# First token tile awaited chunk by chunk, and low parts moved ahead of the sigmoid's product in the first gated unit

### Which function is being tuned?

```python
xn = rmsnorm(h, norm_g[i, 0])
if i < N_A_LAYERS:
    y, buf = short_conv(xn, w_in[i], w_conv[i], w_out[i], conv_bufs[i])   # starts with xn @ w_in
...
h = h + rmsnorm(swiglu(rmsnorm(h, norm_g[i, 2]), w_gate[i], w_up[i], w_down[i]), norm_g[i, 3])

def swiglu(x, w_gate, w_up, w_down):
    return (jax.nn.silu(x @ w_gate) * (x @ w_up)) @ w_down
```

### What was edited?

First, ScalarE counts each of the first seven chunks of the first tile on the semaphore `t_hi`, which is used nowhere else that early, and TensorE and VectorE wait for the chunk that they read next; later waits on `t_hi` are raised by seven. The first tile's eighth chunk and the other tiles are awaited as before. Second, in the first gate unit of each layer VectorE makes the next unit's R11 low part before it takes F1 from PSUM, and multiplies by the first sigmoid only behind the next unit's F2 low part.

```diff
+        X_HIGHS = C - 1
...
                 for c in range(C):
                     ins = A(xs_hi[:, c, t0:t0 + n], h[:, c, t0:t0 + n], ACT.Copy, scale=vecT[:, c, ROW_G:ROW_G + 1])
+                    if t == 0 and c < X_HIGHS:
+                        ins.then_inc(t_hi, 1)
                 ins.then_inc(xs_hi_ready, 1)
...
                 dve.wait_ge(tr_dve, 3 * t + 3)
-                dve.wait_ge(xs_hi_ready, XS0["in"] + t + 1)
+                if t:
+                    dve.wait_ge(xs_hi_ready, XS0["in"] + t + 1)
                 for c in range(C):
+                    if t == 0 and c < X_HIGHS:
+                        dve.wait_ge(t_hi, c + 1)
+                    elif t == 0:
+                        dve.wait_ge(xs_hi_ready, XS0["in"] + 1)
...
-                    dve.wait_ge(t_hi, 8 * layer + k)
+                    dve.wait_ge(t_hi, X_HIGHS + 8 * layer + k)
...
                     dve.wait_ge(part_taken, PARTS * U + 3)
+                    if first:
+                        form_low(U + 1, R11)
                     gate_part(U, 1, F1, s3)
                     part(U, F1, s2, s2)
-                    gate_act(G, 0)
-                    form_low(U + 1, R11)
+                    if not first:
+                        gate_act(G, 0)
+                        form_low(U + 1, R11)
                     gate_part(U, 2, R22, s3)
                     form_low(U + 1, F2)
+                    if first:
+                        gate_act(G, 0)
                     dve.wait_ge(part_taken, PARTS * U + 5)
                     gate_part(U, 3, F4, s2)
                     gate_act(G, 1)
...
                 for c in range(C):
+                    if u == 0 and t == 0 and c < X_HIGHS:
+                        pe.wait_ge(t_hi, c + 1)
+                    elif u == 0:
+                        pe.wait_ge(xs_hi_ready, XS0["in"] + t + 1)
                     wh, wl = weights(u, slice(c * P, (c + 1) * P))
...
             for t in range(NT):
-                pe.wait_ge(xs_hi_ready, XS0["in"] + t + 1)
                 start_high(0, t)
```

More of the change, by code:

```diff
@@ L934, in gate_ready @@
                     G_TT(quarter(q), quarter(q), rb_half(q), ALU.mult).then_inc(g_ready, 1)
-                pool.wait_ge(t_hi, 8 * layer + 2)
+                pool.wait_ge(t_hi, X_HIGHS + 8 * layer + 2)
                 token_sum(t3_low, t3_low, t3_high, ALU.subtract)
-                pool.wait_ge(t_hi, 8 * layer + 3)
+                pool.wait_ge(t_hi, X_HIGHS + 8 * layer + 3)
                 pool.wait_ge(t_sum, 3 * layer + 1)
@@ L2274, in t4_split @@
                     cs = slice(2 * half, 2 * half + 2)
-                    dve.wait_ge(t_hi, 8 * layer + 7 + half)
+                    dve.wait_ge(t_hi, X_HIGHS + 8 * layer + 7 + half)
                     TT(t4_lo[:, cs, :], t4_low[:, cs, :], t4_hi[:, cs, :].bitcast(F32), ALU.subtract).then_inc(t_lo, 1)
@@ L2280, in t4_first @@
                     dve.wait_ge(acc_ready, NT * (b0 + 8))
-                    dve.wait_ge(t_hi, 8 * layer + 4)
+                    dve.wait_ge(t_hi, X_HIGHS + 8 * layer + 4)
                     for c in range(2 * half, 2 * half + 2):
```

### Where does the old version spend its time?

One profiled execution on the slowest core, in us unless ns is written; L12 is line 12 of the kernel. 1 busy time (PEld: TensorE's weight loads), 2 busy tenths in 40 slices (PEclk: granted clock), 3 DMA queues, 4 the chain that ended last, 5 costly groups with the idle time before them and its releaser, 6 DMA issues.

```text
span 3007.3 us, 52194 instructions
## 1 busy us (share of the span) xinstructions
PE 2955.0 (98%) x20865; PEld 2828.0 (94%) x20865; DVE 1908.4 (63%) x2721; ACT 1010.7 (34%) x1713; POOL 786.6 (26%) x662
## 2 busy tenths in 40 slices
PE   8999999999999999999999999999999999999999
PEld 8999999999999999999977887669999999999998
DVE  5444277877787777453336776652877787767772
ACT  4111253322231116332235564443532222211262
POOL 1000004676650001000014651210056667300111
PEclk9999999999999999999999999999999999999999
DMA  3111112212232221123257966962212221322212
GB/s 111 43 42 48 44 50 65 87 62 83 73 124 87 87 94 43 43 102 110 95 156 171 211 138 225 394 237 102 72 50 79 80 86 62 120 102 87 74 48 74
DMA packets 248164, 305.53 MB, mean 102 GB/s; under 512 B 20853, under 2 KB 185717, under 8 KB 247682
## 3 DMA queue, kind: packets, MB, share of 16 engines
q1 hardware_dynamic: 223922, 222.59, 23.2%
q0 software_dynamic: 24016, 79.77, 8.7%
HBM read 238.47 MB, written 47.07 MB: 95 GB/s over the span
## 4 chain that ended last, share of the span: by engine, by line
PE 80%; DVE 5%; issue 2%; ACT 2%; DMA 0%; POOL 0%; DVEq 0%; ACTq 0%
PE psum L2865 20%; PE psum L2867 20%; PE psum L2866 20%; PE psum L2891 2%; PE psum L3502 2%; PE psum L3477 2%; PE psum L2885 2%; PE psum L2886 2%; PE psum L3462 1%; PE psum L3567 1%; PE psum L3463 1%; PE psum L3626 1%; PE psum L3430 1%; PE psum L3432 1%; PE psum L3431 1%
## 5 line engine op out<-in xcount | busy, mean ns | idle before, releaser
L2865 PE MATMUL psum<-xs_hi,form_high 128*128 128x272 f32 x1152 | 332.6, 289 | 2.5 <-DVE form_low L2256 1.5
L1175 ACT ACTIVATE w_hi<-raw 128x1024 fp32r<-128x1024 f32 x118 | 125.0, 1059 | 618.3 <-DMA raw<-in_w_down 300.8
L2867 PE MATMUL psum<-xs_hi,form_low 128*128 128x272 f32 x1152 | 332.4, 289 | 0.0
L2866 PE MATMUL psum<-xs_lo,form_high 128*128 128x272 f32 x1152 | 331.9, 288 | 0.0
L2867 PE MATMUL psum<-hid_hi,w_lo 128*128 128x384 f32 (+1 forms) x1008 | 330.3, 328 | 0.0
L2865 PE MATMUL psum<-hid_hi,w_hi 128*128 128x384 f32 (+1 forms) x1008 | 330.0, 327 | 0.0
L2866 PE MATMUL psum<-hid_lo,w_hi 128*128 128x384 f32 (+1 forms) x1008 | 329.4, 327 | 0.0
L2405 DVE TENSOR_TENSOR y<-y,psum 128x384 f32<-128x384 f32 (+1 forms) x480 | 246.1, 529 | 114.1 <-PE psum L2867 113.2
L2885 PE MATMUL psum<-xs_hi,w_hi 128*128 128x384 f32 (+1 forms) x912 | 294.2, 327 | 0.0
L2886 PE MATMUL psum<-xs_hi,w_lo 128*128 128x384 f32 (+1 forms) x912 | 293.0, 326 | 0.0
L2865 PE MATMUL psum<-xs_hi,w_hi 128*128 128x384 f32 (+1 forms) x864 | 285.6, 331 | 0.2
(11 more groups left out here) (395 smaller groups left out, 7132.9 us busy)
## 6 DMA issues: line engine op xcount, KB each, us to landing
v_page<-in_cache_v POOLq DMA_DIRECT2D x64, 512.0 KB, 6.8
kpage<-in_cache_k SPq DMA_DIRECT2D x60, 512.0 KB, 7.8
hid_scratch<-gbuf SPq DMA_DIRECT2D x88, 272.0 KB, 2.2
hid_raw<-hid_scratch SPq DMA_DIRECT2D x22, 1088.0 KB, 5.3
raw<-in_w_down SPq DMA_DIRECT2D x42, 512.0 KB, 6.3
pair<-in_w_gate SPq DMA_DIRECT2D x36, 512.0 KB, 4.2
pair<-in_w_up SPq DMA_DIRECT2D x36, 512.0 KB, 4.7
raw<-in_w_in SPq DMA_DIRECT2D x24, 512.0 KB, 3.6
```

The costliest lines, as they stand in the source:

```text
L1175: A(out[:, :], src[:, :], ACT.Copy).then_inc(hi_ready, 1)
L2865: M(out, wh, xh, start=first, stop=False)
L2866: M(out, wh, xl, start=False, stop=False)
L2867: return M(out, wl, xh, start=False, stop=last)
```

### What were the times without the change?

| | |
|---|---|
| time, median of 3 runs | 3008.29 us (3006.14 to 3008.48) |
| time of the profiled execution | 3009.01 us |
| its span | 3007.3 us |
| mean granted TensorE clock | 0.998 of full speed |
| TensorE busy | 2955.0 us (98%) |
| VectorE busy | 1908.4 us (63%) |
| ScalarE busy | 1010.7 us (34%) |
| GpSimd busy | 786.6 us (26%) |

### Faster or slower?

New time over old: 1.0017, so close to no change.

The changed kernel took 3013.63 us in the median of 11 runs (3009.24 to 3017.54), the kernel before 3006.62 us (11 runs, 3005.25 to 3009.32). The ratio is 1.0017 with a 95% interval of 1.0009 to 1.0024: 2.7 to 7.2 us slower. The profiled execution was one of the quickest, 3009.54 us with a span of 3007.9 us, so its trace shows only a part of the loss.

The account below looks back on a forecast made before the run. The prediction took TensorE, busy 98% of the span, to bound the kernel. It summed -1.2 us at the start and 2 x 1.0 us over the layers to +0.8 us: 3008.8 us, range 3005.8 to 3011.3.

Parts of the forecast that it names:

- The start: First token tile: TensorE's 1.22 us stand until ScalarE has written all eight chunks goes; 1.2 us won, expected to be kept.
- the sigmoid's product: First gated unit of each layer: behind two low parts and a partial sum, it ends near 532.1 instead of 530.11 us.
- the first product's wait of 0.38 us: First gated unit of each layer: TensorE's wait for the next unit's first low part goes, 0.8 us over both layers.
- The lateness per layer: First gated unit of each layer: third product starts near 538.4 instead of 537.41 us; 1.0 us lost, first gain included.
- GpSimd's chain of three steps: Behind the sigmoid's product: scaling, norm, fourth form slide by up to 2 us, partly made up by less VectorE overlap.
- the rival that the forecast named: First gated units: GpSimd's steps at 1.3 us catch up, 0.4 us per layer won, 3006.3 us; no chance of its own.

### Why was the prediction wrong?

The change made the kernel 5 us slower (ratio 1.0017, 1.0009 to 1.0024), and the forecast had 0.8 us. The main cause is the new order in each layer's first gated unit: TensorE waits 2.3 us in front of the next unit's third product, which costs 1.3 us of lateness per layer, and in most of the traced cases its clock then falls to half for 3.4 us, which costs another 1.5 us. The new order alone, with the start left as it was, took 3014.13 us beside 3008.15 us before.

- The start was forecast to give 1.2 us, kept to the end. The gain is right: TensorE began the projection at 17.08 us in place of 18.27, and the traces with the new start are 1.14 to 1.38 us ahead behind it, still 0.7 to 1.2 us at 500 us. That it is kept to the end is not shown: from 600 to 2200 us the traces shift by -2.5 to +2.0 us with the loads and half-clock spells there, and the start alone took 3006.76 us beside 3008.15 with an interval that includes no gain (ratio 0.9987 to 1.0005).
- VectorE was forecast to stand 0.75 us for a high part, the sigmoid's product to end about 2 us later, and the first product's wait of 0.38 us to go. The wait went and the product came about 2.2 us later (531.16 us after 530.11, in a trace that is 1.1 us early there). But VectorE stood 1.28 us, because the low part moved ahead waits not only for its high part, ready at 526.59 us, but also for a form that GpSimd ended at 527.07 us. The product was no later than forecast because it took 0.71 us in place of 1.86.
- The lateness per layer was put at 1.0 us, first gain included. It was a third larger: in the six pairs (a layer's first gated unit and the unit behind it), in four traces, whose clock stayed up or was kept up, TensorE lost 1.28 to 1.37 us. GpSimd's chain of three steps behind the sigmoid's product (scaling, norm, fourth form) made up some 0.8 us: it took 4.4 us from its start to its end in place of 5.25. In the rival that the forecast named, the steps at 1.3 us let the chain catch up. Two of the three ran so (1.37 and 1.29 us, the norm 1.84 us), and it did not catch up.
- The step that failed is this lateness term: it priced the longer wait as a delay alone and put at nothing, without a reason, what the wait does to TensorE's clock. The forecast's own figures make the wait about 1.7 us (0.36 before, the first product 0.38 us earlier, the third 1.0 us later); it was 2.3 us. In three traces the clock fell to half behind four of six such waits, and the pair then cost 2.83 us, 1.5 us more. With 16 thrown-away matmuls in the wait, the third product as late as before, the clock stayed at 1.00 behind all four waits of two traces, and the time was 3010.12 us beside 3012.64 us for the whole change and 3007.73 us for the kernel before, on one chip.
- Added up: -1.2 us from the start, 2 x 1.35 us of lateness and, for each fall, 1.5 us of clock give 1.5 us without a fall and 4.5 us with one in each layer; four in six give 3.5 us. The measured interval is 2.7 to 7.2 us with 5.1 in the middle, so 0.6 to 1.6 us of the middle stays unexplained, inside the spread of the times. How often the clock falls in executions without a profile was not seen directly. Their mean clock, averaged over the listed runs, was 0.9959 in 11 runs of the whole change and 0.9971 with the wait filled. By an estimate from the traces, one spell of 3.4 us at half clock lowers the mean by 0.0006 (1.7 of 3,010 us), so the whole change has about two spells more per execution, close to one per layer.
- The forecast time of 3008.8 us doesn't follow from its own sum: 3008.29 plus 0.8 is 3009.1. The other case's 3006.3 (1.2 and 0.8 us less) does.
- The chance given to slower by over 0.2% was 0.02. The ratio's middle stays just under that bound and its interval crosses it, so this chance was too small.

The Trainium skill (TensorE: Matmul & The Clock Gate, Part 1) says that TensorE's clock has two levels, 1.2 GHz after idling and 2.4 GHz after being busy, and that how many matmuls a kernel runs at the lower one varies from run to run. The traces agree: 0.50 and 1.00 are the levels, and the same wait was followed by the fall in layer 0 of one trace and in layer 1 of the other. The Trainium skill (SBUF — State Buffer, Who interferes with whom) says that a VectorE instruction with two inputs in SBUF contends with GpSimd reading there. The trace agrees: the sigmoid's product took 1.86 us beside GpSimd's scaling before, and 0.71 us after the move, when GpSimd stood idle.

### What carries over to other kernels?

When TensorE bounds a kernel, a reordering that takes away two waits of 0.4 us and leaves one of 2.3 us is no trade at par: the long wait can cost a stretch at half clock behind it, here 1.5 us beside 1.35 us of lateness. Before work is moved ahead on a helper engine, follow everything that it waits for, here a GpSimd form that was long ready in the old place, and what the work pushed back releases, here GpSimd's three steps to the third product's low part. Where a view names one releaser for a wait on several semaphores, compare it with when each was ready. Where single runs spread by more than the effect, compare the start of the same matmul across traces, stretch by stretch: it gave each part of this change to one or two tenths of a microsecond.

### What did the runs show of the hardware?

In the four falls behind the 2.3 us wait, the clock fell 0.7 to 1.5 us after TensorE had begun again, and it stayed at half for 3.4 us in which TensorE worked without a break. The waits of 2.29 to 2.32 us were followed by a fall in four of six cases, those of 1.57 and 1.58 us in neither, and the waits filled down to some 0.35 us in none of four.

The length of the wait alone does not decide it. In the trace of the kernel before, a wait of 2.34 us that ended at 1843.40 us, in the attention layer, was followed by no fall (granted clock 1.00 from there to 1848 us). In the trace with the start alone, a wait of 1.16 us that ended at 1604.18 us was (0.50 from 1604.2 to 1607.6 us). The two cases at 1.57 us therefore don't show a safe length, and what decides between the cases stays open here.

That the same kernel's execution time varies with the clock is plain in the listed runs of the change: 3009.2 to 3011.1 us at 0.996 to 0.997, 3013.6 to 3017.5 us at 0.994 to 0.995.
